# The order of the attention heads in a decoder block reversed: head 0 first, head 7 last

## The diff under test

The list that says which head is worked on in which pass is turned round. Every pass still projects the head of the next pass, the last pass still projects none, and pairs of heads still share one load of projection weights. Head 0 now shares its pass with the projections of head 1, and head 7 has a pass without projections.

```diff
 NPROJ = 20
-HEADS = [7, 6, 5, 4, 3, 2, 1, 0]
+HEADS = [0, 1, 2, 3, 4, 5, 6, 7]
```

## The computation

```python
def diff_attention(q, k, v, lam, slopes):        # slopes[h] = 2 ** -(h + 1), h = 0..7
    ...
        s = jnp.einsum('bqhmd,bkhmd->bhmqk', qi, k) * scale
        s = s - slopes[None, :, None, None, None] * dist_i.astype(jnp.float32)
        s = jnp.where(causal, s, NEG_INF)
        p = jax.nn.softmax(s, axis=-1)
        a = p[:, :, 0] - lam * p[:, :, 1]
        return jnp.einsum('bhqk,bkhe->bqhe', a.astype(v.dtype), v)
...
h = rms_norm(x, norm_g[l])
q, k, v, z_a, u, vb, z_b, g_a, g_b = jnp.split(h @ w_in[l], split_idx, axis=-1)
o = rms_norm(diff_attention(qh, kh, vh, lam, slopes), subln_g[l], SUBLN_EPS) * (1.0 - lam_init)
y_a = o.reshape(B, S, WIDTH_A) * jax.nn.silu(z_a)
y_b = spatial_gating(jax.nn.gelu(u), jax.nn.gelu(vb), ...) * jax.nn.silu(z_b)
merged = sigmoid(g_a) * (y_a @ w_a[l]) + sigmoid(g_b) * (y_b @ w_b[l])
x = x + merged @ w_out[l]
return rms_norm(x, final_g)
```

## The kernel as it stood

| | |
|---|---|
| time, median of 3 runs | 1325.62 us (1325.38 to 1352.64) |
| the profiled execution, span of its slowest core | 1325.8 us |
| TensorE matmul busy | 1233.2 us (93%) |
| ScalarE busy | 711.5 us (54%) |
| VectorE busy | 565.3 us (43%) |
| attention pass of a heavy head (205 to 309.5 us) | 104.5 us |
| pass of head 2 (614 to 694 us) | 80 us |
| pass of head 1 (694 to 765 us) | 71 us |
| pass of head 0 (765 us to the first matmul of the third stage at 804.17 us) | 39 us |

### Profiler output for the unedited kernel

How to read it: one execution, slowest core, us unless ns; L and a number is a source line. 1 busy time by engine, 2 the same in 40 slices (tenths; PEclk the granted TensorE clock), 3 DMA queues, 4 the chain that set the end, 5 groups by cost and what they waited for, 6 DMA issues and landing times.

```text
span 1325.8 us, 27351 instructions; the slowest of 8 cores (1319.5 to 1325.8 us)
## 1 busy us (share of the span) xinstructions
PE 1233.2 (93%) x9886; PEld 682.6 (51%) x9886; DVE 565.3 (43%) x1041; ACT 711.5 (54%) x1131; POOL 133.4 (10%) x184
## 2 busy tenths in 40 slices
PE   3689999999999999999998979999999999999997
PEld 2364575575565566465473634444555444444443
DVE  5763224224223323423435467830347412233367
ACT  5767787777777777676664564333333211111144
POOL 1001001002001002001111150010000001101000
PEclk9899999999999999999999968999999999999999
DMA  9932000004000003000000090234244205265024
GB/s 251 293 90 34 1 2 2 1 2 49 1 2 2 2 1 39 12 1 2 1 2 1 2 125 4 32 44 53 33 107 85 49 1 64 64 128 64 1 80 175
DMA packets 64193, 63.05 MB, mean 48 GB/s; under 512 B 2880, under 2 KB 53440, under 8 KB 64064
## 3 DMA queue, kind: packets, MB, share of 16 engines
q0 software_dynamic: 49920, 25.17, 15.5%
q1 hardware_dynamic: 14144, 36.12, 8.4%
HBM read 78.06 MB, written 8.39 MB: 65 GB/s over the span
## 4 chain that ended last, share of the span: by engine, by line
PE 82%; ACT 6%; DVE 4%; issue 4%; DMA 2%; POOL 1%; SPq 1%; ACTq 0%; DVEq 0%; POOLq 0%
PE psall L618 29%; PE psall L560 13%; PE psall L521 13%; PE psall L527 9%; PE psall L544 9%; ACT sb_P L756 5%; PE psall L686 4%; PE psall L635 3%; DMA sb_xt<-x 2%; POOL sb_P L477 1%; DVE sb_KT L861 1%; PE psall L493 1%; SPq L406 1%; PE psall L661 1%; PE psall L651 1%
## 5 line engine op out<-in xcount | busy, mean ns | idle before, releaser
L756 ACT ACTIVATE sb_P<-psall,sb_bias 128x256 bf16<-128x256 f32 (+3 forms) x696 | 498.4, 748 | 206.7 <-PE psall L544 203.0
L560 PE MATMUL psall<-sb_V,sb_P 128*128 128x130 bf16 x3192 | 278.7, 223 | 41.0 <-ACT sb_P L756 23.6
L618 PE MATMUL psall<-sb_hT_own,sb_wh 128*128 128x512 bf16 x1280 | 294.5, 379 | 0.0
L560 PEld LDWEIGHTS psall<-sb_V,sb_P 128*128 128x128 bf16 x3192 | 207.9, 98 | 125.8 <-issue 84.7
L618 PEld LDWEIGHTS psall<-sb_hT_own,sb_wh 128*128 128x128 bf16 x1280 | 123.3, 98 | 139.9
L544 PE MATMUL psall<-sb_QT,sb_KT 64*128 64x512 bf16 (+3 forms) x1060 | 181.3, 340 | 0.8 <-ACT sb_V L721 0.8
L783 ACT ACTIVATE sb_tA<-psall 128x512 bf16<-128x512 f32 x96 | 57.3, 597 | 219.4 <-PE psall L618 219.3
L477 POOL TENSOR_TENSOR sb_P<-sb_P,sb_trim 128x256 bf16<-128x256 bf16 x128 | 90.2, 705 | 603.2 <-ACT sb_P L756 603.1
L864 DVE CAST sb_V<-psall 128x512 bf16<-128x512 f32 x58 | 40.1, 691 | 161.5 <-PE psall L527 161.5
L544 PEld LDWEIGHTS psall<-sb_QT,sb_KT 64*128 64x128 bf16 x1060 | 50.8, 93 | 89.2 <-issue 47.9
L861 DVE CAST sb_KT<-psall 128x512 bf16<-128x512 f32 x63 | 43.5, 690 | 111.1 <-PE psall L521 111.1
(11 more groups left out here) (119 smaller groups left out, 1009.5 us busy)
## 6 DMA issues: line engine op xcount, KB each, us to landing
sb_xt<-x SPq DMA_DIRECT2D x32, 512.0 KB, 14.1
sb_wh<-w_in POOLq DMA_DIRECT2D x24, 512.0 KB, 11.4
sb_o_n<-x SPq DMA_DIRECT2D x8, 512.0 KB, 10.4
sb_YA<-x SPq DMA_DIRECT2D x8, 512.0 KB, 10.9
out<-sb_o_n SPq DMA_DIRECT2D x16, 256.0 KB, 2.1
out<-sb_YA SPq DMA_DIRECT2D x16, 256.0 KB, 2.2
sb_wK<-w_in POOLq DMA_DIRECT2D x4, 512.0 KB, 8.4
sb_wQ<-w_in POOLq DMA_DIRECT2D x4, 512.0 KB, 12.7
```

Of the source, the lines that this page charges most:

```text
L560: mm = e.matmul(reg, lhsT=P[n % NP][:, m, i * 128:(i + 1) * 128], rhs=V[p % 2][:, NOWN * which + j, :], start=first, stop=False, skip_grou ...
L618: mm = e.matmul(bank(b), lhsT=wt[:, dc, c4 * 128:(c4 + 1) * 128], rhs=srcT[:, dc, tg * 512:(tg + 1) * 512], start=(dc == 0), stop=(dc == 7))
L756: ex = e.activation(out=P[n % NP][:, :, a:b], in_=S[:, :, a:b], func=AF.Exp, scale=0.125, bias=bias[:, col:col + 1])
```

## A guess before measuring

TensorE was taken to bound every pass with projections. Head 0 with projections (66 us) plus head 7 alone (88) minus 143.5 removed gave +10.5 us; 8 us for the clock made +18.5: 1344 us, range 1331 to 1364.

## Timing with the edit

Slower: a run takes 1.1% more time than it did.

The changed kernel takes 1340.82 us, median of 4 runs, lowest 1339.76. Its ratio to the kernel before is 1.0112, with a 95% interval of 1.0089 to 1.0135: about 15 us slower, or 12 to 18 us. In some executions of any of these kernels the cores of one die run at a lower clock and take longer (here one of the four, 1449.66 us); ratios and comparisons leave them out.

A forecast was written before the change was run, and what follows sets the result against it.

The forecast's parts named there:

- Head 0 with projections: Added pass of head 0 beside projections: 66 us, about 5 us under head 1 for 28 fewer blocks.
- Head 7 alone at full clock: Added last pass, head 7 without projections: ScalarE's chain at 1.20 us a step, about 88 us with the diagonal steps.
- The clock: In part of head 7's pass alone the clock falls, TensorE bounds at about 1.5 us a full step, then recovers: 8 us.
- Had the clock never fallen: Case of the last pass, head 7 alone, with no fall of the clock: the kernel takes 1336 us.
- The other side: Clock at 1.2 GHz for all of the heavy last pass: 117 us instead of 88, kernel 1365 us; over 2% slower 0.31.

## Afterwards

### Why the prediction was right

**The main cause.** The kernel got slower because the pass without projections now belongs to a heavy head, whose chain of exponentials leaves TensorE waiting. In that pass TensorE waited 13.5 us for ScalarE's exponentials with head 7 and 1.2 us with head 0, and was idle for 22.0 against 9.4 us in all. Head 7 saves only 12.6 us by having no projections beside it (104.7 to 92.1 us), because ScalarE's chain holds it; head 0 saves 25.9 us (65.0 to 39.1 us), because its projections have only ScalarE's 26 us of work to hide behind. The difference, 13.3 us, is nearly all of the measured 15. With the exponentials of the last pass alone cut to half their columns, the changed kernel was back at the time of before (ratio 1.0001): head 7's last pass then took 77.6 us, so it saved 27.1 us by having no projections, about as much as head 0.

**Head 0 with projections.** It was scaled by the number of blocks from the passes of heads 2 and 1 to 66 us. It took 65.0 us, with TensorE busy for 56.39 of them. In the order 7, 6, 5, 4, 1, 0, 2, 3 it took 67.6 us, so the figure holds within 3 us.

**Head 7 alone at full clock.** It was put at 88 us: 1.20 us for a full step, from the exponential, the P-V matmuls behind it and the next scores. The steps took 1.175 us: the loop was the one that was written out, and only the way from an exponential to the P-V matmuls, estimated at 0.2 us, took 0.15. With the weight loads moved behind the first masks, the clock stayed at 1.00 and the pass took 87.9 us. ScalarE's 80 us alone would have been 8 us short; what fills them is that each second exponential has to wait for TensorE to finish P-V and scores (0.23 us), and the shorter diagonal steps. That 88 was met within 0.1 us is in part luck: the step was 0.025 us too long, which over the 56 full steps of the 80 is 1.4 us, and nothing was worked out for the diagonal steps.

**The clock.** This term was mis-sized: 8 us were put on a falling clock, and it was at most 4.3 us (92.1 against 87.9 us), with a part of GpSimd's stall in it. With the loads moved, a core whose mean clock in the pass was 0.98 took 89.0 us and one with 1.00 took 87.9. The reason given, that TensorE works only part of each step, did not hold: in full steps it was busy 14.07 of 18.20 us and the clock stayed at 1.00. It fell behind the first eight steps (5.21 of 9.80 us busy), in which GpSimd issued weight loads between the masks that P-V waits for, and once more for a shorter stretch behind narrow steps. The forecast of +18.5 us was too high chiefly by this term; head 0 with projections was 1 us less than forecast, and the passes of heads 1 and 3 together were 2.8 us longer, which the sum had left unchanged. Had the clock never fallen, the prediction gave 1336 us; with the loads moved, and the clock at 1.00 in the last pass on six of eight cores, the kernel took 1337.98 us.

**The other side.** A clock at 1.2 GHz for all of the heavy pass, the strongest way to over 2% slower, did not come: the last pass ran at a mean clock of 0.94. As forecast, TensorE was busy throughout at the lower clock (5.50 of 5.50 us from 735.2 us on) and was then given the full one again. The 117 us put on that case do not follow from the prediction's own steps: 1.5 against 1.20 us make 110 us out of 88. Full steps at the lower clock took 1.52 us here. Head 0 alone, with 29.75 of 39.10 us busy at a mean clock of 0.56, did not get it back until the next stage.

**Other candidates.** The place of the light heads costs nothing that is seen: with heads 2 and 3 first and head 0 still last the kernel took 1324.41 us (one execution), and head 2 in first place 79.1 us. With head 3 last and the heavy heads first as before the ratio was 1.0104, nearly as much as with head 7 last. With the weight loads moved behind the masks the changed kernel still had a ratio of 1.0084.

**How far the account reaches.** With head 3 as the one without projections, it saves as little as head 7 (94.0 to 81.5 us). That was not foreseen from ScalarE's work, which gave 76 us. Head 3 ran at a mean clock of 0.83, and on another core at 0.87 it took 79.7 us, so the clock may make up the 5 us; that was not tried by itself.

What a page says of the hidden work: the Trainium skill, in "TensorE: Matmul & The Clock Gate", section "Wait — 56ns, not 53.3ns?", has a matmul of 512 columns follow the last after 215.7 ns and one of 128 columns after 55.6 ns at full clock. By that the 96 long and 256 short matmuls of a head's projections are an estimated 34.9 us of TensorE, of which head 7 hides about 22 and head 0 about 9. The trace agrees on the first figure: in the third stage 48 matmuls of 512 columns took 10.52 us in a row; less the 0.38 us that a single one takes, that is 0.216 us from one to the next. The second was not compared, and no run here measures the projections alone.

### What to carry to other kernels

When filler work of one engine runs beside stages of unequal weight and one stage must go without it, compare for each stage its time with the filler and without, not its weight: the stage with the largest difference should be the bare one. A stage held by another engine gains little from losing its filler, here 12.6 us, while a light one gained 25.9. For the bare stage, write out the loop through the buffers (exponential, P-V, next scores, divided by the two steps in flight); it gave 1.20 us where the busy time alone said 1.11, and 1.175 us were measured. The clock has to be looked at as well: head 3 is lighter than head 7 and gained no more (12.5 us), at a mean clock of 0.83.

### What was not expected of the hardware

- TensorE busy for 77% of the time, in bursts with gaps of 0.41 us, kept the full clock in the full steps of head 7 without projections (14.07 of 18.20 us, clock 1.00). In head 3 without projections the clock fell more often, behind the narrower steps where a group of four query blocks ends: 0.50 from 763.3 to 773.5 us, 1.00 in the full steps behind it.
- At the lower clock TensorE was busy 9.05 of 10.20 us in that stretch, the last 4 us of it with full-width steps, before the clock rose. In head 0 without projections, where no step has full width, it stayed low for about 37 us on the slowest core of the kernel before. What makes it fall or rise there was not tried by itself.
